# Expert weights by halves, GpSimd products with two operands, rope on one engine, another order of the last down steps

**Trace summary.** How to read it: one execution, slowest core, us unless ns; L and a number is a source line. 1 busy time by engine, 2 the same in 40 slices (tenths; PEclk the granted TensorE clock), 3 DMA queues, 4 the chain that set the end, 5 groups by cost and what they waited for, 6 DMA issues and landing times. The chain is left out here.

```text
span 3575.2 us, 45144 instructions
## 1 busy us (share of the span) xinstructions
PE 3133.8 (88%) x18476; PEld 2403.7 (67%) x18476; DVE 1283.3 (36%) x1522; ACT 1031.3 (29%) x1486; POOL 390.6 (11%) x236
## 2 busy tenths in 40 slices
PE   6987666878757999998878999999999889789999
PEld 4974562323226888786776888788879764678887
DVE  3236741111114332335344332433232455533322
ACT  3115410000003221335223221422232447532222
POOL 3972000000000000100101000100010008210000
PEclk8998888998988999999899999999999999899999
DMA  5433158999973333230013332233223210223322
GB/s 218 146 116 143 39 226 336 427 428 428 428 312 102 94 102 103 67 90 20 2 60 83 94 101 99 83 96 102 95 71 94 82 38 2 85 69 94 94 94 89
DMA packets 301955, 487.07 MB, mean 136 GB/s; under 512 B 15617, under 2 KB 259804, under 8 KB 288494
## 3 DMA queue, kind: packets, MB, share of 16 engines
q1 hardware_dynamic: 297034, 467.35, 37.6%
q10 hardware_dynamic: 2468, 9.20, 0.6%
q0 software_dynamic: 2304, 8.39, 0.6%
HBM read 457.62 MB, written 27.28 MB: 136 GB/s over the span
## 5 line engine op out<-in xcount | busy, mean ns | idle before, releaser
L435 PE MATMUL psum_banks<-u_high,f_ffn_w_high 128*128 128x512 f32 x1408 | 548.5, 390 | 0.7 <-DVE f_ffn_w_low L2690 0.7
L437 PE MATMUL psum_banks<-u_high,f_ffn_w_low 128*128 128x512 f32 x1408 | 548.0, 389 | 0.0
L436 PE MATMUL psum_banks<-u_low,f_ffn_w_high 128*128 128x512 f32 x1408 | 548.0, 389 | 0.0
L2673 DVE TENSOR_TENSOR f_ffn_w_low<-weight_pieces,f_ffn_w_high 128x2048 fp32r<-128x2048 f32 x128 | 293.4, 2292 | 403.4 <-ACT f_ffn_w_high L2634 403.4
L2634 ACT ACTIVATE f_ffn_w_high<-weight_pieces 128x2048 fp32r<-128x2048 f32 x128 | 244.0, 1907 | 325.8 <-PE psum_banks L437 322.1
L435 PEld LDWEIGHTS psum_banks<-u_high,f_ffn_w_high 128*128 128x128 f32 x1408 | 264.5, 188 | 59.1 <-issue 4.2
L437 PEld LDWEIGHTS psum_banks<-u_high,f_ffn_w_low 128*128 128x128 f32 x1408 | 264.4, 188 | 55.2
L436 PEld LDWEIGHTS psum_banks<-u_low,f_ffn_w_high 128*128 128x128 f32 x1408 | 264.5, 188 | 54.4
L435 PE MATMUL psum_banks<-f_ffn_w_high,f_hidden_high 128*128 128x512 f32 x704 | 274.2, 390 | 3.6 <-issue 3.6
L1970 PE MATMUL psum_banks<-expert_ring,experts_x_t 128*64 128x512 f32 x1024 | 241.1, 627 | 37.6 <-DMA expert_ring<-in_expert_w_up 36.0
L437 PE MATMUL psum_banks<-f_ffn_w_high,f_hidden_low 128*128 128x512 f32 x704 | 273.9, 389 | 0.0
(11 more groups left out here) (655 smaller groups left out, 5684.7 us busy)
## 6 DMA issues: line engine op xcount, KB each, us to landing
expert_ring<-in_expert_w_gate SPq DMA_DIRECT2D x32, 2048.0 KB, 35.1
expert_ring<-in_expert_w_up SPq DMA_DIRECT2D x32, 2048.0 KB, 36.3
expert_ring<-in_expert_w_down SPq DMA_DIRECT2D x32, 2048.0 KB, 40.4
weight_pieces<-in_ffn_w_gate SPq DMA_DIRECT2D x88, 512.0 KB, 4.0
weight_pieces<-in_ffn_w_up SPq DMA_DIRECT2D x88, 512.0 KB, 5.3
weight_pieces<-in_ffn_w_down SPq DMA_DIRECT2D x88, 512.0 KB, 4.1
weight_pieces<-in_odd_w_in SPq DMA_DIRECT2D x20, 1024.0 KB, 5.3
mix_in_mod_w<-in_w_ada SPq DMA_DIRECT2D x32, 512.0 KB, 3.6
```

The lines of the kernel that those rows point to most:

```text
L435: nc.tensor.matmul(out, lhs.high, rhs.high, start=start, stop=False, skip_group_check=True)
L436: nc.tensor.matmul(out, lhs.high, rhs.low, start=False, stop=False, skip_group_check=True)
L437: return nc.tensor.matmul(out, lhs.low, rhs.high, start=False, stop=stop, skip_group_check=True)
L2673: nc.vector.tensor_tensor(w.low[:, j], raw[:, j], w.high[:, j].bitcast(F32), ALU.subtract).then_inc(w_low, 1)
```

**Old kernel.**

- median of three runs: 3582.72 us
- profiled execution, its own time: 3577.07 us
- its span: 3575.2 us
- PE, DVE, ACT, POOL busy: 88%, 36%, 29%, 11%
- expert gate and up matmuls (L1970), 1024: 241.1 us busy, first at 568.0 us
- expert down matmuls (L2001), 512: 117.7 us busy
- expert transfers: 96 of 2048 KB

**Computes.**

```python
x = h_lat @ w_in                                   # 12 chunks of 256 columns; beside it silu(c) @ w_ada
q_l = apply_axial_rope(dq_l, cos, sin)             # rope on q and k, four tiles of 128 tokens
def expert_block(args):                            # 16 units of two experts, 64 rows each
    xi, e = args
    return (jax.nn.silu(xi @ w_gate[e]) * (xi @ w_up[e])) @ w_down[e]
def swiglu(x, w_gate, w_up, w_down):               # four times, 512 tokens, hidden 2816
    return (jax.nn.silu(x @ w_gate) * (x @ w_up)) @ w_down
x = x + 0.5 * rmsnorm(swiglu(...), post_gain)      # then rmsnorm for the next stage
```

**Patch.** Each expert piece is asked for, waited for and released in two halves of its contraction, with a semaphore for each half; the transfers are 1024 KB, twice as many. The GpSimd products take the factor as a broadcast second operand. GpSimd turns all four rope tiles. The last two down steps of a feed-forward block are interleaved by tile, and the transposes of tiles 0 and 1 stand between their matmuls; ScalarE and VectorE take the tiles of the seam in another order.

```diff
-            factor, w, to = self.act[:, 0, q:q + 1], self.w[:, n % 2], self.sums[b]
+            w, to = self.w[:, n % 2], self.sums[b]
+            factor = self.act[:, 0, q:q + 1].unsqueeze(2).to_broadcast([P, self.HALVES, BANK])
             if q == 0:
-                nc.gpsimd.tensor_scalar(to, w, factor, None, ALU.mult).then_inc(self.summed, 1)
+                nc.gpsimd.tensor_tensor(to, w, factor, ALU.mult).then_inc(self.summed, 1)
                 continue
-            nc.gpsimd.tensor_scalar(w, w, factor, None, ALU.mult).then_inc(self.scaled, 1)
+            nc.gpsimd.tensor_tensor(w, w, factor, ALU.mult).then_inc(self.scaled, 1)
...
-        turns = [(s.sb(f"rope_a{n}", [P, 2, 512]), s.sb(f"rope_b{n}", [P, 2, 512]),
-                  s.sem(f"rope_products{n}"), s.sem(f"rope_ok{n}")) for n in range(2)]
+        rope_buffers = s.sb("rope_a", [P, 2, 512]), s.sb("rope_b", [P, 2, 512]), s.sem("rope_products"), s.sem("rope_ok")
...
-            rope(k, pool, nc.gpsimd, table, tiles[0:3], *turns[0])
+            rope(k, pool, nc.gpsimd, table, tiles, *rope_buffers)
...
-            rope(k, v, nc.vector, table, tiles[3:4], *turns[1])
...
+HALVES = 2
+HALF = KD * HID // HALVES
+
+
+def piece_load(eng, ring, n, half, pair, weights, sem):
 
     w, rows = weights[n % PIECES], (KD, KD, HT)[n % PIECES]
+    part = slice(half * HALF, (half + 1) * HALF)
     for a, e in enumerate(pair):
-        eng.dma_start(ring[n % RING][:, a], expert_weights(w, e, rows)).then_inc(sem, 16)
+        eng.dma_start(ring[n % RING][:, a, part], expert_weights(w, e, rows)[:, part]).then_inc(sem, 16)
...
-                        if n >= R:
-                            used = (n - R) // PIECES + 1
-                            if (n - R) % PIECES == 0:
-                                sp.wait_ge(gate_mm, used)
-                            elif (n - R) % PIECES == 1:
-                                sp.wait_ge(up_mm, used)
-                            else:
-                                sp.wait_ge(down_mm, used)
-                        piece_load(sp, ring, n, pair, weights, w_in[n % R])
+                        for half in range(HALVES):
+                            if n >= R:
+                                used = (n - R) // PIECES + 1
+                                if (n - R) % PIECES == 0:
+                                    sp.wait_ge(gate_mm if half else gate_half, used)
+                                elif (n - R) % PIECES == 1:
+                                    sp.wait_ge(up_mm if half else up_half, used)
+                                else:
+                                    sp.wait_ge(down_mm if half else down_half, used)
+                            piece_load(sp, ring, n, half, pair, weights, w_in[n % R][half])
...
-            def arrived(n):
+            def arrived(n, half):
                 if block_e is None and n < R:
-                    pe.wait_ge(k.experts_in[n], PAIR * 16)
+                    pe.wait_ge(k.experts_in[n][half], PAIR * 16)
                 else:
                     ahead = block_e is None
-                    pe.wait_ge(w_in[n % R], PAIR * 16 * (n // R + (0 if ahead else 1)))
+                    pe.wait_ge(w_in[n % R][half], PAIR * 16 * (n // R + (0 if ahead else 1)))
...
-            def side(u, part, bank, sem):
+            def side(u, part, bank, half_sem, sem):
                 n = u * PIECES + part
-                arrived(n)
                 for q in range(KD):
+                    if q % (KD // HALVES) == 0:
+                        if q:
+                            last.then_inc(half_sem, 1)
+                        arrived(n, q // (KD // HALVES))
...
-                    arrived(n)
                     for c in range(HT):
+                        if c % (HT // HALVES) == 0:
+                            if c:
+                                last.then_inc(down_half, 1)
+                            arrived(n, c // (HT // HALVES))
...
+    def turn(self, pe, t):
         nc = self.k.nc
         if self.u is None:
             return
+        if t > 1 or self.ready is None:
+            pe.wait_ge(self.product_ok, t + 1)
+            pe.wait_ge(self.squares, t + 1)
+            keep_busy(self.k, 2 * t, 2)
+        pe.wait_ge(self.xn_v if t % 2 else self.xn_s, t // 2 + 1)
+        for i in range(KD):
+            last = nc.tensor.transpose(self.banks(t)[:, i, :], self.xn[:, t % 2, i * P:(i + 1) * P], self.k.c("ident"))
+        last.then_inc(self.turned, 1)
+
+    def settle(self, pe):
+        if self.u is not None:
+            pe.wait_ge(self.low_ok, 1)
+            keep_busy(self.k, 0, 3)
+
+    def tensor(self, pe):
         for t in range(NT):
-            if t or self.ready is None:
-                pe.wait_ge(self.product_ok, t + 1)
-                pe.wait_ge(self.squares, t + 1)
-                keep_busy(self.k, 2 * t, 2)
-            pe.wait_ge(self.xn_v if t % 2 else self.xn_s, t // 2 + 1)
-            for i in range(KD):
-                last = nc.tensor.transpose(self.banks(t)[:, i, :], self.xn[:, t % 2, i * P:(i + 1) * P], self.k.c("ident"))
-            last.then_inc(self.turned, 1)
-        pe.wait_ge(self.low_ok, 1)
-        keep_busy(self.k, 0, 3)
...
+        if self.ready is not None:
+            branch(0)
+            branch(1)
+            sums(0)
+            scaled(0)
+            sums(1)
+            branch(2)
+            high(0)
+            high(1)
+            branch(3)
+            sums(2)
+            scaled(2)
+            sums(3)
+            high(2)
+            high(3)
             return
         branch(0)
...
+        if self.ready is not None:
+            invert(1)
+            normed(1)
+            scaled(2)
+            add(2)
+            low(0)
+            scaled(3)
+            invert(2)
+            add(3)
+            low(1)
+            invert(3)
+            normed(3)
+            low(2)
+            low(3)
+            return
...
-            def down(b, j, first=False, final=False):
+            def down(b, j, first=False):
                 pe.wait_ge(w_low, b + (FF_T + 1))
                 if first:
                     pe.wait_ge(whole_ok, FF_T + 2)
-                if final:
-                    pe.wait_ge(h_low, FF_T)
-                else:
+                pe.wait_ge(h_low, b * 2 + 2)
+                for a in range(2):
+                    for t in range(NT):
+                        last = down_tile(b, j, a, t, first and a == 0, False)
+                last.then_inc(down_mm, 1)
+
+            def down_tile(b, j, a, t, start, stop):
+                rows = hidden[:, b * 2 + a, t * P:(t + 1) * P]
+                for half in range(2):
+                    cols = a * D + half * BANK
+                    last = product(nc, k.ps[:, 2 * t + half, :], rows, w[:, j, cols:cols + BANK], start, stop)
+                return last
+
+            def down_last(b, t):
+
+                if t == 0:
+                    pe.wait_ge(w_low, b + (FF_T + 1))
                     pe.wait_ge(h_low, b * 2 + 2)
-                for a, t in [(a, t) for t in range(NT) for a in range(2)] if final else [(a, t) for a in range(2) for t in range(NT)]:
-                    rows = hidden[:, b * 2 + a, t * P:(t + 1) * P]
-                    for half in range(2):
-                        cols = a * D + half * BANK
-                        last = product(nc, k.ps[:, 2 * t + half, :], rows, w[:, j, cols:cols + BANK], first and a == 0, final and a == 1)
-                    if final and a == 1:
-                        last.then_inc(tile_mm, 1)
-                if not final:
-                    last.then_inc(down_mm, 1)
-
-            for b in range(downs):
-                down(b, b % 2, first=b == 0, final=b == downs - 1)
-            seam.tensor(pe)
+                for a in range(2):
+                    last = down_tile(b, b % 2, a, t, False, b == downs - 1 and a == 1)
+                if b == downs - 1:
+                    last.then_inc(tile_mm, 1)
+
+            for b in range(downs - 2):
+                down(b, b % 2, first=b == 0)
+            for t in (0, 1):
+                down_last(downs - 2, t)
+            for t in (0, 1):
+                down_last(downs - 1, t)
+            down_last(downs - 2, 2)
+            down_last(downs - 1, 2)
+            seam.turn(pe, 0)
+            down_last(downs - 2, 3)
+            seam.turn(pe, 1)
+            down_last(downs - 1, 3)
+            for t in (2, 3):
+                seam.turn(pe, t)
+            seam.settle(pe)
```

More of the change, by code:

```diff
@@ L151, in __init__ @@
         self.scattered = es.enter_context(nc.semaphore("rows_scattered"))
-        self.experts_in = [es.enter_context(nc.semaphore(f"first_experts_in{n}")) for n in range(RING)]
+        self.experts_in = [[es.enter_context(nc.semaphore(f"first_experts_in{n}_{half}")) for half in range(2)] for n in range(RING)]
         self.gate_in = es.enter_context(nc.semaphore("expert_gate_in"))
@@ L1864, in expert_weights @@
```

(35 more changed lines are left out.)

**Predicted.** Each of four places had its own bound, weight transfers limiting the expert stage (DMA share 0.98). The terms -8 - 3 + 0.5 gave about -11 us: likeliest 3572 us, between 3562 and 3584.

**After the run.** Run time stayed within half a per cent, down by 0.35%.

| | before | after |
|---|---|---|
| median of six runs each | 3579.68 us (3575.4 to 3583.63) | 3566.28 us (3565.01 to 3571.3) |
| ratio, 95% interval | | 0.9965 (0.9952 to 0.9978) |
| profiled execution: its time, its span | 3577.07, 3575.2 us | 3567.04, 3565.2 us |
| column sums of the modulation start (L236, L237) | 258.8 us | 242.4 us |
| load-ahead stage starts (first expert transfer) | 492.3 us | 475.7 us |

By the ratio the kernel takes 12.5 us less (7.9 to 17.2), 0.35%. The marks in the table show where the profile gained and where it lost: 16.4 us gained before the column sums, 6.3 us lost again between the load-ahead stage and the first expert matmul, 2.7 us more lost in the expert stage, 5.1 us gained in the seams.

The account below looks back on a forecast made before the run.

Parts of the forecast that it names:

- GpSimd products: Projection: three pieces per chunk shrink by about 3 us; chunk loads queue behind piece loads, so some TensorE idle returns: -3 us.
- Expert pieces by halves: Expert stage: halves cannot raise the transfer rate and act only at the stream's start and end: together -8 us.
- the two ends of the transfer stream: Expert stage: stream restarts about 4 us earlier at the start; last down step runs half early, another 4 us.
- Rope on one engine: All four rope tiles on GpSimd end at 296.5 us instead of 287.1; VectorE's chain no longer last: 0 to +1 us.
- strongest counter-case: TensorE stalls 3 us in each seam and halved transfers cost 2% of 470 us of weights, giving 3592 us.
- Seams: Three feed-forward seams: 15 us tail shrinks to some 12, but two 1.4 us turns and some waiting precede the last matmul: 0.

**Why the prediction was right in its total and wrong in its parts.**

The kernel became 12.5 us faster (7.9 to 17.2), and the forecast was 11 us. **The main cause is the GpSimd product**: with it alone the kernel took 3564.28 us against 3578.61, ratio 0.9958 (0.9941 to 0.9975), 15 us less, as much as the whole change.

- **GpSimd products, forecast -3 us, measured -15 us.** The forecast saw that the chunk loads of the projection queue behind piece loads that wait for GpSimd, and then capped the gain by TensorE's idle time in a window of 160 us, 9.1 us, and took a third of it. The mechanism was right; the term was mis-sized. (It also took 2398 ns, the price of the addition, for the new product, which came to 2169 ns.) Over the whole projection the idle time was 16.8 us, and nearly all of it went. The better reading was the pace: three products and three additions of 3.5 and 2.4 us are 17.7 us, the chunk loads came 17.95 us apart, and in the trace after, with TensorE idle for 1.3 of 185 us, they come 15.5 us apart. GpSimd's busy time, 156.4 of 160 us, pointed the same way. That the wait went through the queue is shown by a kernel with the old products, in which ScalarE asks for the chunks: 14.7 us less (ratio 0.9959, 0.9945 to 0.9973). There GpSimd was still busy for 153.6 of 160 us and TensorE for 159.4, so a high busy share alone does not make an engine the pace.
- **Expert pieces by halves, forecast -8 us, measured +11.8 us alone** (ratio 1.0033, 1.0018 to 1.0047) and +8.6 us within the change. This step failed. The forecast priced the two ends of the transfer stream and nothing of the cost of asking. The ends did gain in the trace, 3.2 and 2.1 us where 4 us each had been forecast: the stream restarts 5.4 us after the first expert matmul instead of 8.6, and the last matmul ends 8.5 us after the stream (1030.8 to 1039.3) instead of 10.6 (1036.3 to 1046.9), the stream's end taken from the DMA share of windows of 10 us. But the stages that load five pieces ahead end only when their last transfer has been issued, and twice as many transfers take longer to issue: from the first issue to the next stage's start it is 8.9 instead of 3.5 us in the first of them and 4.6 instead of 2.5 us in the second, about 7 us on the path. With the pieces ahead asked for whole, the kernel took 3.9 us more than before instead of 11.8. And the stream ran at 422 GB/s instead of 427, 1.2% of some 460 us or 5.5 us (an estimate), about as much as the two ends gained. So the stage itself did not gain: from first to last expert matmul it took 478.1 to 480.3 us in the five traces with whole pieces and 479.3 to 481.1 us in the three with halves, 478.3 and 481.0 in the two profiles compared. The forecast had this second cost only as part of its strongest counter-case, at 2%, and the first not at all.
- **Rope on one engine, forecast 0 to +1 us, 0 in the trace.** GpSimd's four tiles took 37.0 us (37.6 forecast), VectorE's chain ended 4.9 us ahead of them instead of being last, and the part from the column sums to the next stage stayed at 38.6 us, against 38.7. The last engine changed, not the end. No kernel had the rope alone, so no time confirms it.
- **Seams, forecast 0.** The tail behind the last matmul fell from 15.1 to 11.8 us, as forecast; the two early groups of transposes were over in about 1.1 us each and waited for nothing, where 1.4 us each and some waiting had been charged. In the trace after, each seam is 1.2 to 2.3 us shorter, and the three feed-forward blocks with a seam took 1128.1 to 1129.3 us together in the three traces with the new order and 1133.0 to 1135.5 us in the five with the old one. So by the traces the term was not 0 but 5 to 6 us less. With rope and seams alone the kernel took 1.4 us less, between 4.7 less and 1.8 more: the times alone do not contradict 0.

So the total was met by luck: a gain five times larger than priced met a loss in place of the largest gain. Without the halves the change gained 21.1 us (ratio 0.9941, 0.9925 to 0.9956).

How GpSimd and VectorE hold each other up is seen in the rows: GpSimd's old product took 4.88 us beside VectorE's split and 2.85 us otherwise, and the split 4.12 us where its shortest is 2.29. The Trainium skill's page "SBUF — State Buffer", section "SBUF: two separate sides", says that GpSimd and a VectorE instruction with two SBUF inputs take the ports that they share one whole instruction at a time, when the GpSimd instruction reads SBUF; the trace agrees, with about 2 us added on either side.

What stays open: why one issue of a 1024 KB transfer takes 2.1 us (the median; 0.43 us for 2048 KB). In the middle of the stage, from 707 to 748 us, the issues on SP stand end to end in the profile after, while before SP issued for 6.5 us between 705 and 750 us; whether this holds the stream to 422 GB/s or only follows from a queue that is full is not shown. Open too is whether the parts add up, since their times alone come to 4.6 us less.

**What to carry to other kernels.**

Where two streams share one queue, the one whose buffers come free late can set the pace of both, as here: compare the busy time of each engine for one turn of the loop with the turn's period, before capping a gain by the idle share of TensorE, and see from the issue times whether a load was asked for later than its buffer was free (5.6 us later here). Halving a transfer doubles what has to be issued; where a stage ends with its last issue, that lies on the path (about 7 us here), and in this stream, which was at its rate, it helped only at the two ends.

**What was not expected of the hardware.**

The rate of the stream fell with the size of its transfers: 16 KB for each partition and transfer gave 427 to 428 GB/s in the middle of the stage in all five kernels with whole pieces, 8 KB gave 422 GB/s in all three with halves. The halves also double the number of transfers, and no run parts the two.

Between executions the part from the end of the first seam to the next split of an input (1478.3 to 1909.3 us before), which no kernel here changed, took from 431.0 us (before) to 438.2 us (halves only inside the expert stage); in the profile after it was 436.1. TensorE's mean granted clock there, between its two levels of 1.2 and 2.4 GHz, was 0.91 of full speed in the two shortest (before and the new products alone, 431.0 and 432.0 us) and 0.89 in the six others (435.8 us and more). The profile of before is thus the shortest there, and the difference of the two profiled spans, 10 us, is less than that of the medians.
